# One pass of sums for the final norm and the next block's first norm, sums of three norms moved between other products, and constant matmuls in the gaps

## The chip, the cores and the metric

The kernel runs on one core of a Trainium2 chip, as one program. The metric is the time of one execution on the device in microseconds; the kernel before took 2152.0 us, median of three runs (2149.73 to 2152.05). The core has these engines: TensorE (matmuls), VectorE, ScalarE, GpSimd, and SyncE, which only issues transfers. Each works through its own queue in order, and they wait for each other on semaphores.

## The reference, cut to what matters

The reference is a chain of two small networks over 512 tokens of width 1024. The first has a state space layer, two gated feed-forward layers and a stick-breaking attention. The second has a softmax attention over the 512 tokens and 256 context tokens, and a Hyena layer. What is computed around the change:

```python
x = x + conv_ffn(rms_norm(x, norm_ffn[1]), ...)      # last layer of the first block
x = rms_norm(x, norm_final)                          # its final norm
# second block
h_lat = rms_norm_2(x, norm_w[0]) * (1 + scale) + shift      # scale, shift from ada_w, c
h_ctx = rms_norm_2(ctx, norm_w[0]) * (1 + scale_c) + shift_c
x = x + gate * attn_mixer(h_lat, h_ctx, ...)
h = rms_norm_2(x, norm_w[1]) * (1 + scale) + shift
x = x + gate * hyena_mixer(h, ...)
return rms_norm_2(x, final_norm_w)
```

Here `rms_norm(x, g) = x * rsqrt(mean(x*x) + 1e-6) * g`, over the width. All of it is float32.

## The kernel before, in words

The activations lie transposed: `X[:, k, :]` is feature tile k of 8 (128 features on the partitions, 512 tokens on the free axis). Names used below:

- A wide norm (names in `WIDE_NORMS`) has these steps. ScalarE squares the eight tiles of X. TensorE multiplies each with a matrix of ones; four small matmuls of 32 columns for each tile put the sums of the four token blocks into four strips of partitions of one PSUM bank. ScalarE takes the root of the sums (`rows_of`, 128 x 128), VectorE the reciprocal, TensorE broadcasts it to all partitions (`spread`, line 526, four matmuls that pick one row by a column of the identity), and VectorE multiplies each tile by it and by the gain.
- `sums(name, ks)` (line 477) issues the sums of some tiles, so that they can stand between other products; `norm(name)` (line 507) issues all eight, and for most wide norms `spread` too. `keep_clock(n)` (line 468) issues n matmuls of 256 constant columns, whose result nobody reads; float32 matmuls are two records each in the trace.
- Weights that are split into a high and a low part come in halves of 128 x 1024 (or 768). SyncE loads a half into `raw`, ScalarE writes the high part (`split_hi`, line 1227), GpSimd the low part (`split_lo`, line 1681), and `lin_split` or the down projection uses both. There are two buffers: split n waits until TensorE has read half n - 2.
- A feed-forward layer `ffn(l)` has 44 tiles of its up projection and then eight of its down projection (`down`, lines 724 to 726), each of which reads three halves, the third of 768 columns. With n counted from the layer's first half, halves 44 to 46 are those of m = 0, 47 to 49 those of m = 1, and so on. ScalarE issues its splits in a loop near line 1369; in layer 0 it puts squares for the norm `kv` between them.
- Behind the down projection of layer 1, TensorE issues `norm("final")`, `norm("nw0")` and `norm("ctx")`, one after the other, and then `lin("qa")` (line 543), which waits for the scaled and shifted tiles in `HA`. ScalarE and VectorE go through the same three norms in order. The context is loaded by GpSimd into `XC` once all of the down projection is done.
- Behind the tiles of `wo2` (the softmax attention's output) TensorE issues `norm("nw1")` and then the matmuls of the Hyena filters (line 1048). Behind the tiles of `wo3` it issues `norm("final2")`, and VectorE writes the output tiles, which SyncE stores in pairs.
- PSUM has eight banks, handed out in turn by `take`, which waits until the last reader of the bank has released it.

Of the kernel before, what the change touches and what calls it, by code (L numbers as in the profile page):

```python
# [27 lines left out]
P = 128  # L28
# [30 lines left out]
for _name, _w in (("mix0", 8), ("mix1", 8), ("ffn0", 8), ("ffn1", 8), ("kv", 8), ("final", 8), ("nw0", 8),  # L59
                  ("nw1", 8), ("final2", 8), ("conv0", 4 * FT), ("conv1", 4 * FT), ("adab0", 24), ("adab1", 24),  # L60
                  ("qn", 1), ("kn", 1), ("mq", 2), ("mkv", 1), ("hyw", 72), ("hyb", 24), ("skip", 16),
                  ("c", 16), ("fw", 3)):
    COLS[_name] = _n
    _n += _w
# [6 lines left out]
def build(nc, A, out):  # L71
    ctx = ExitStack()
    with ctx:
# [38 lines left out]
        def col(n, i=0, r=P):  # L112
# [13 lines left out]
            "rn_ready",  # L126
# [315 lines left out]
        R_RELEASE = {"final": ("h_ready", 16), "nw0": ("h_ready", 24), "ctx": ("h_ready", 32),  # L442
                     "final2": ("out_done", 8)}
        WIDE_NORMS = ("mix0", "ffn0", "kv", "ffn1", "final", "nw0", "ctx", "nw1", "final2")

        def sq_of(name, k):

            return bigv(P1 + k * L, L) if name in ("mix0", "ffn0", "ffn1") else sq[:, (k % 4) * L:(k % 4 + 1) * L]

        def rows_of(name):  # L450

            i, n = WIDE_NORMS.index(name), norm_src(name)[1]
            return rms[0:n // 4, (i % 2) * P:(i % 2 + 1) * P]
# [5 lines left out]
        def _(pe):  # L459
# [10 lines left out]
            def sums(name, ks):  # L470

                o = take(pe, ("norm", name)) if ks[0] == 0 else ps(("norm", name))
                for k in ks:
                    pe.wait_ge(S["sq_ready"], n_sq[0] + 1)
                    n_sq[0] += 1
                    for j in range(4):
                        i = pe.matmul(o[32 * j:32 * j + 32, 0:P], mat("ones")[:, 0:32],
                                      sq_of(name, k)[:, j * P:(j + 1) * P], start=k == 0, stop=k == KT - 1,
                                      skip_group_check=True)
                    if name == "kv" and k < KT - 1:  # L480
# [16 lines left out]
            def norm(name):  # L497

                src, n, m, _ = norm_src(name)
                keep_clock(3 if name == "nw0" else 0)  # L500
                o = take(pe, ("norm", name))
                for k in range(len(src)):
# [9 lines left out]
                    if k < len(src) - 1:  # L512
                        i.then_inc(S["sq_used"], 1)
                fills(i, ("norm", name))
                if name in WIDE_NORMS and name not in ("mix0", "ctx", "nw1"):
                    spread(name)

            def spread(name):

                key, r, n = ("rb", name), R_RELEASE.get(name), norm_src(name)[1]  # L520
                keep_clock(3 if name in ("final", "nw0", "final2") else 0)
                o = take(pe, key, release=r and (S[r[0]], r[1]))
                pe.wait_ge(S["rn_ready"], WIDE_NORMS.index(name) + 1)
                for j in range(n // P):
                    pick = mat("ident")[0:n // 4, 32 * j:32 * j + 1].broadcast_to([n // 4, P])
                    i = pe.matmul(o[:, j * P:(j + 1) * P], pick, rows_of(name), start=True, stop=True)
                fills(i, key)
# [179 lines left out]
            def ffn(l):  # L707
# [6 lines left out]
                for m in range(KT):  # L714
# [20 lines left out]
                    if l == 0 and m == 4:  # L735
                        sums("kv", range(4))
# [122 lines left out]
            norm("final")  # L859


            norm("nw0")
            norm("ctx")
            nh[0] += 8
            lat = lambda k: HA[:, k, LC:LA]
            lin("qa", A["in_q"], 2, lat, wait=h_wait, beside=lambda m: spread("ctx") if m == 1 else None)
            enter_halves([full(("down1", 7))])
            nh[0] += 8
            pe.wait_ge(S["h_ready"], nh[0] + 8)
            nh[0] += 8  # L870
            s, wp = panel(pe, A["in_kv"][0][:, :], KT)
            for seg, (a, b) in enumerate(((0, LC), (LC, LA))):
                key = ("ka", seg)
                o = take(pe, key)
                for k in range(KT):
                    i = pe.matmul(o[:, 0:b - a], wp[:, k, 0:P], HA[:, k, a:b], start=k == 0, stop=k == KT - 1)
                fills(i, key)
            for t2 in range(2):
                key = ("va", t2)
                o = take(pe, key)  # L880
                for t_ in range(3):
                    for k in range(KT):
                        t0 = (3 * t2 + t_) * P
                        i = pe.matmul(o[:, t_ * P:(t_ + 1) * P], HA[:, k, t0:t0 + P], wp[:, k, P:2 * P],
# [8 lines left out]
            for seg, (a, b) in enumerate(((0, LC), (LC, LA))):  # L893
                for what, c0, c1, r0 in (("ckv", 0, P, 0), ("kpe", P, 192, 64)):
                    key = (what, seg)
                    o = take(pe, key)
                    for k in range(KT):
                        i = pe.matmul(o[r0:r0 + c1 - c0, 0:b - a], wp[:, k, c0:c1], HA[:, k, a:b], start=k == 0,
# [116 lines left out]
            def hidden(m):  # L1015
                if m not in HID_BESIDE:
# [6 lines left out]

            enter_halves([full(("s", 39))])
            lin_split(lambda t: ("wo2", t), A["attn_w_out"], 8, lambda k: pe.wait_ge(S["g_hi"], k + 1),
                      lambda k: pe.wait_ge(S["g_lo"], k + 1), beside=hidden, x_base=32, h=H_PARTS["wo2"])
# [3 lines left out]
            norm("nw1")  # L1030
# [86 lines left out]
            def convolve(t):  # L1117
# [11 lines left out]
                if t in BACK_AT:  # L1129
# [8 lines left out]
                      lambda k: pe.wait_ge(S["z_lo"], k + 1), x_base=40, h=H_PARTS["wo3"])  # L1138
            norm("final2")
# [31 lines left out]
        def _(act):  # L1171
# [66 lines left out]
            def row(name, k):  # L1238
                x_wait(k)
                gained(name, k)  # L1240
                if name == "kv" and k >= 4:
# [3 lines left out]
            def root(name):  # L1245
                act.preload_act_table_set("sqrt_and_others")
                act.wait_ge(*full(("norm", name)))
                frees(act.activation(rows_of(name), ps(("norm", name))[:, 0:P], ACT.Sqrt, bias=eps, scale=1.0 / D),
                      ("norm", name))
                n_x[0] += 8  # L1250
                n_used[0] += 7 * (name == "kv")
# [84 lines left out]
            def ffn(l):  # L1336
# [31 lines left out]
                gate_hi(FT - 1)  # L1368
                for n in range(n0 + 2 * FT + 2, n0 + HALVES):
# [68 lines left out]
            norm("final", ready=x_wait)  # L1438
            n_x[0] += 8
            norm("nw0", ready=lambda k: act.wait_ge(S["h_ready"], 8 + k + 1))  # L1440
            act.wait_ge(S["ctx_in"], 16)
            norm("ctx")
            def lat_parts(ks):

                for k in ks:
                    act.wait_ge(S["h_ready"], 16 + k + 1)
# [94 lines left out]
            for t in range(6):  # L1541
                split_hi(HALVES_AT["wo2"] + t + 2)
                if t == 3:
                    hidden(0)
            hidden(1)
            act.wait_ge(S["hid_ready"], 2)
            norm("nw1", ready=x_wait)
            n_x[0] += 8
# [74 lines left out]
            norm("final2", ready=x_wait)  # L1623
# [3 lines left out]
        def _(pool):  # L1627
# [188 lines left out]
        def _(dve):  # L1816
# [263 lines left out]
            def ada_finish():  # L2080
# [3 lines left out]
                for l in range(2):  # L2084
# [11 lines left out]
                    own()  # L2096

# [26 lines left out]
            def ffn(l):  # L2124
# [44 lines left out]
                def finish(m):  # L2169
                    if m == 0:  # L2170
                        ada_reduce(46)
                        ada_reduce(47)
                        ada_finish()
                add_x(f"down{l}", beside=finish if l else beside, factor=8 + 16 * l, then=None if l else "kv")
# [75 lines left out]
            norm("final", lambda k: col("final", k), lambda k: X[:, k, :])  # L2250
            dve.wait_ge(S["h_ready"], 16)
            norm("nw0", lambda k: adac(0, 1, k), lambda k: HA[:, k, LC:LA], shift=lambda k: adac(0, 0, k))
            norm("ctx", lambda k: adac(0, 1, k, 1), lambda k: HA[:, k, 0:LC], shift=lambda k: adac(0, 0, k, 1))
# [142 lines left out]

            add_x("wo2", lambda m: adac(0, 2, m), beside=hidden)
# [245 lines left out]
def layouts(i):  # L2643
# [54 lines left out]
    for q, n in enumerate(("hy_freq_2", "hy_ffn_b1_2", "hy_ffn_b2_2")):  # L2698
# [10 lines left out]
        "c": np.stack([_fm(g("c_2")[0]), _fm(g("c_ctx_2"))], axis=2).reshape(P, 16), "fw": fw,  # L2709
    }  # L2710
# [18 lines left out]
```

## Time and profile before

| | |
|---|---|
| median of three runs | 2152.0 us (2149.73 to 2152.05) |
| the profiled execution | 2150.77 us |
| its span, first to last instruction | 2149.0 us |
| TensorE busy (matmul) | 2067.6 us, 96% |
| VectorE busy | 1349.7 us, 63% |
| ScalarE busy | 816.1 us, 38% |
| GpSimd busy | 780.0 us, 36% |
| mean granted clock of TensorE | 0.991 |
| share of TensorE in the chain that ended last | 85% |

Times in the profile are microseconds from the first instruction. A row of a timeline has the start, the duration, the engine (PE is TensorE, DVE is VectorE, ACT is ScalarE, POOL is GpSimd, SP is SyncE), the line of the kernel, the operation, what it writes and reads, how many instructions are merged in it, and in brackets how long the engine had been idle before and who ended that. Matmuls overlap, so durations of two that follow each other add up to more than the time that they take.

### The profile page before, as it was taken

Reading aid. Unit: us, or ns where it says so; the run is one execution under the profiler, and the core shown is the slowest. Engines: PE = TensorE matmul, PEld = TensorE weight load, DVE = VectorE, ACT = ScalarE, POOL = GpSimd, SP = SyncE. Lnnn points to the kernel's source line nnn. Section 1 sums busy time; section 2 is a strip of 40 time slices with the busy share of each in tenths; the row PEclk is TensorE's granted clock in tenths of the full one; section 3 lists DMA queues with packets and bytes.
Section 4 is the critical chain, followed back from the end, with each engine's and each line's share of the span. In section 5 each row is a group of like instructions: output and inputs, shape, how many; then the busy total and the mean of one; then the engine's idle time right before and its main releaser. Section 6 shows DMA issues by size and latency. Waiting matters only on the chain.

```text
span 2149.0 us, 28157 instructions
## 1 busy us (share of the span) xinstructions
PE 2067.6 (96%) x11066; PEld 1606.5 (75%) x11066; DVE 1349.7 (63%) x2324; ACT 816.1 (38%) x1185; POOL 780.0 (36%) x470
## 2 busy tenths in 40 slices
PE   7949999999999999999999999899999999999998
PEld 6847788888778877788888884675877646777786
DVE  8563399995647368578886014338775774477752
ACT  3414333333234268433333123255664342322222
POOL 6714455654545531244444430023000332311232
PEclk9979999999999999999999999999999999999999
DMA  5032344443335431144443333013001214122221
GB/s 190 2 45 87 100 138 137 138 147 110 122 122 137 107 80 30 50 128 146 147 145 96 97 113 111 22 49 86 2 21 57 101 79 156 70 78 79 108 77 61
DMA packets 58147, 202.69 MB, mean 94 GB/s; under 512 B 10649, under 2 KB 11849, under 8 KB 54335
## 3 DMA queue, kind: packets, MB, share of 16 engines
q1 hardware_dynamic: 40464, 157.25, 23.1%
q0 software_dynamic: 13824, 42.47, 6.5%
q10 hardware_dynamic: 3728, 1.18, 0.3%
q8 instruction: 88, 1.44, 0.3%
q14 instruction: 43, 0.35, 0.0%
HBM read 179.37 MB, written 10.49 MB: 88 GB/s over the span
## 4 chain that ended last, share of the span: by engine, by line
PE 85%; DVE 7%; ACT 4%; POOL 2%; issue 1%; DMA 1%; SPq 0%; DVEq 0%; ACTq 0%; POOLq 0%
PE psum L674 15%; PE psum L681 15%; PE psum L675 15%; PE psum L724 3%; PE psum L725 3%; PE psum L726 3%; PE psum L1110 3%; PE psum L1068 3%; PE psum L1095 2%; PE psum L996 2%; PE psum L974 2%; PE psum L964 2%; PE psum L563 2%; POOL w_lo L1681 1%; PE psum L543 1%
## 5 line engine op out<-in xcount | busy, mean ns | idle before, releaser
L1681 POOL TENSOR_TENSOR w_lo<-raw,w_hi 128x1024 fp32r<-128x1024 f32 (+1 forms) x224 | 566.6, 2530 | 821.3 <-ACT w_hi L1227 821.1
L1227 ACT ACTIVATE w_hi<-raw 128x1024 fp32r<-128x1024 f32 (+1 forms) x224 | 233.8, 1045 | 837.4 <-PE psum L681 643.5
L674 PE MATMUL psum<-h_hi,w_hi 128*128 128x512 f32 x800 | 319.1, 399 | 1.6 <-ACT h_hi L1321 1.0
L675 PE MATMUL psum<-h_hi,w_lo 128*128 128x512 f32 x800 | 311.7, 390 | 0.0
L681 PE MATMUL psum<-h_lo,w_hi 128*128 128x512 f32 x800 | 197.9, 389 | 0.0
L674 PE MATMUL psum<-f_lo,w_hi 128*128 128x512 f32 x480 | 189.6, 395 | 2.3 <-POOL w_lo L1681 2.2
L675 PE MATMUL psum<-f_lo,w_lo 128*128 128x512 f32 x480 | 187.2, 390 | 0.0
L674 PEld LDWEIGHTS psum<-h_hi,w_hi 128*128 128x128 f32 x800 | 150.3, 188 | 38.5 <-ACT h_hi L1321 3.3
L675 PEld LDWEIGHTS psum<-h_hi,w_lo 128*128 128x128 f32 x800 | 150.3, 188 | 32.1 <-issue 2.2
L681 PEld LDWEIGHTS psum<-h_lo,w_hi 128*128 128x128 f32 x800 | 150.0, 188 | 31.3 <-issue 0.2
L724 PE MATMUL psum<-f_hi,w_hi 128*128 128x512 f32 x352 | 138.2, 393 | 0.6
L725 PE MATMUL psum<-f_hi,w_lo 128*128 128x512 f32 x352 | 137.2, 390 | 0.0
L1217 ACT ACTIVATE big<-psum 128x384 f32<-128x384 f32 (+3 forms) x158 | 78.0, 535 | 128.9 <-PE psum L974 47.9
L681 PE MATMUL psum<-f_lo,w_hi 128*128 128x512 f32 x496 | 124.1, 390 | 0.0
L681 PEld LDWEIGHTS psum<-f_lo,w_hi 128*128 128x128 f32 x496 | 92.8, 188 | 19.5 <-issue 0.4
L674 PEld LDWEIGHTS psum<-f_lo,w_hi 128*128 128x128 f32 x480 | 90.1, 188 | 22.6 <-issue 2.4
L675 PEld LDWEIGHTS psum<-f_lo,w_lo 128*128 128x128 f32 x480 | 90.2, 188 | 18.2
L2151 DVE SCALAR_TENSOR_TENSOR ffn_buf<-scr,cols,ffn_buf 128x511 f32<-128x511 f32 x44 | 71.9, 1633 | 43.5 <-ACT ffn_buf L1356 43.4
L726 PE MATMUL psum<-f_lo,w_hi 128*128 128x512 f32 x224 | 87.2, 389 | 0.0
L724 PEld LDWEIGHTS psum<-f_hi,w_hi 128*128 128x128 f32 x352 | 66.1, 188 | 17.0 <-POOL w_lo L1681 2.7
L725 PEld LDWEIGHTS psum<-f_hi,w_lo 128*128 128x128 f32 x352 | 66.1, 188 | 13.1
L1835 DVE RECIPROCAL rms<-rms 128x512 f32<-128x512 f32 (+1 forms) x9 | 27.0, 2997 | 76.4 <-ACT rms L1206 76.4
(439 smaller groups left out, 4107.9 us busy)
## 6 DMA issues: line engine op xcount, KB each, us to landing
raw<-in_ffn_w_up SPq DMA_DIRECT2D x88, 512.0 KB, 3.6
raw<-in_ffn_w_down SPq DMA_DIRECT2D x32, 512.0 KB, 3.5
raw<-in_hy_in SPq DMA_DIRECT2D x32, 512.0 KB, 5.7
ffn_buf<-in_ada_w POOLq DMA_DIRECT2D x28, 512.0 KB, 5.0
sq<-in_ada_w POOLq DMA_DIRECT2D x20, 512.0 KB, 5.3
raw<-in_ssm_w_glu SPq DMA_DIRECT2D x16, 512.0 KB, 3.6
spec<-big SPq DMA_DIRECT2D x8, 1024.0 KB, 3.9
big<-spec SPq DMA_DIRECT2D x8, 1024.0 KB, 4.8
```

Of the source, the lines that this page charges most:

```text
L674: pe.matmul(o, hi[:, k, :], h_of(k), start=k == 0, stop=False)
L675: pe.matmul(o, lo[:, k, :], h_of(k), start=False, stop=False)
L681: i = pe.matmul(o, hi[:, k, :], l_of(k), start=False, stop=k == KT - 1)
L724: pe.matmul(o, hi[:, k, :], FHI[:, kk, :], start=kk == 0, stop=False)
L725: pe.matmul(o, lo[:, k, :], FHI[:, kk, :], start=False, stop=False)
L726: i = pe.matmul(o, hi[:, k, :], flo(l, kk), start=False, stop=kk == FT - 1)
L1068: i = pe.matmul(o, tab[:, 2 * par + t, f * P:(f + 1) * P], FE[u % 2][:, a // 2, 2 * par + t, :], start=t == 0, stop=t == 1)
L1110: i = pe.matmul(o[:, par * 256:par * 256 + 256], YW[:, f, 2 * q + par, c * P:(c + 1) * P], tab[:, f, par * 256:par * 256 + 256], start=f = ...
L1217: frees(act.activation(dst, ps(key) if src is None else src, func, **kw), key)
L1227: act.activation(w_parts(n)[0], raw[:, (n % 4) * HALF:(n % 4) * HALF + w], ACT.Copy).then_inc(S["w_hi"], 1)
L1681: pool.tensor_tensor(lo, raw[:, (n % 4) * HALF:(n % 4) * HALF + w], hi.bitcast(F32), ALU.subtract) \
L2151: step(STT(g[:, 1:L], z[:, 0:L - 1], col(f"conv{l}", FT + m), g[:, 1:L], ALU.mult, ALU.add))
```

## The change

It has five parts.

1. The sums of the final norm and of `nw0` come from one pass. The scaled activations are x·r·g with r the reciprocal root of the mean of x² and g the gain of the final norm; their own norm needs the sum of x²(g² + 1e-6) instead of x². So each strip of 32 columns of the sums' other operand is half ones and half g² + 1e-6 (`SUM_COLS`, made by VectorE in `ada_finish`), and one root with one of two constants in each row gives both. The gain of the final norm is multiplied into the scale of `nw0`. `qa` gets x times the second factor; the final norm's own result is written to X later, beside `qa`, for the residual.
2. The squares and sums of this norm, and of `nw1` and `final2`, are put between the products of the down projection, of `wo2` and of `wo3`. The last tile's sum stays behind them.
3. The norm of the context moves into the down projection of layer 1. GpSimd issues its load after its half of split 49, ScalarE squares the context after its own half of split 49, TensorE sums it after m = 2 and broadcasts after m = 3, VectorE scales it beside m = 4. It stays in `XC`, and the key and value projections read it there.
4. The shift of the tokens' tiles goes from VectorE to ScalarE.
5. Ten constant matmuls stand ahead of the last tile's sum in each of the three places, and six instead of three ahead of the broadcast of `nw0` and `final2`.

```diff
+        SPACED = ("kv", "nw0", "nw1", "final2")
             def spread(name):
-                keep_clock(3 if name in ("final", "nw0", "final2") else 0)
+                keep_clock(6 if name in ("nw0", "final2") else 0)
...
+                    if m == 4:
+                        sums("nw0" if l else "kv", range(4))
+                    if m >= 5 and l:
+                        sums("nw0", (m - 1,))
+                    if m == 2 and l:
+                        norm("ctx")
+                    if m == 3 and l:
+                        spread("ctx")
...
             ffn(1)
-            norm("final")
-            norm("nw0")
-            norm("ctx")
+            keep_clock(10)
+            sums("nw0", (KT - 1,))
+            spread("nw0")
-            lin("qa", A["in_q"], 2, lat, wait=h_wait, beside=lambda m: spread("ctx") if m == 1 else None)
+            lin("qa", A["in_q"], 2, lat, wait=h_wait, beside=lambda m: spread("final") if m == 1 else None)
...
-            norm("nw1")
+            sums("nw1", (KT - 2,))
+            keep_clock(10)
+            sums("nw1", (KT - 1,))
...
-            norm("final2")
+            sums("final2", (KT - 2,))
+            keep_clock(10)
+            sums("final2", (KT - 1,))
+            spread("final2")
```

On ScalarE, behind the up projection of each layer and, further down, behind the down projection:

```diff
                 gate_hi(FT - 1)
+                if l:
+                    act.preload_act_table_set("sqrt_and_others")
                 for n in range(n0 + 2 * FT + 2, n0 + HALVES):
                     split_hi(n)
                     m = (n - n0 - 2 * FT) // 3
-                    if l == 0 and (n - n0 - 2 * FT) % 3 == 2 and m:
-                        row("kv", m - 1)
+                    if (n - n0 - 2 * FT) % 3 == 2 and m:
+                        if l and m == 1:
+                            context_squares()
+                        row("nw0" if l else "kv", m - 1)
+                        if l and m == 3:
+                            context_root()
...
-            norm("final", ready=x_wait)
-            norm("nw0", ready=lambda k: act.wait_ge(S["h_ready"], 8 + k + 1))
-            act.wait_ge(S["ctx_in"], 16)
-            norm("ctx")
+            row("nw0", 7)
+            root("nw0")
+            for k in range(KT):
+                act.wait_ge(S["lat_scaled"], k + 1)
+                act.activation(HA[:, k, LC:LA], HA[:, k, LC:LA], ACT.Identity, bias=ada[:, 2 * k:2 * k + 1]) \
+                    .then_inc(S["h_ready"], 1)
```

`context_squares` waits for the load of the context (`ctx_in`) and squares its eight tiles of 256 columns. `row` waits for the tile of X, and from the fifth on for the sum that frees its buffer, and squares it. On GpSimd:

```diff
                 split_lo(HALVES_AT["ffn1"] + n)
+                if n == 2 * FT + 5:
+                    pool.wait_ge(*full(("up1", 2 * FT - 1)))
+                    pool.dma_start(XC[:, :, :], A["ctx"][:, :, :]).then_inc(S["ctx_in"], 16)
...
-            for m in range(8):
-                pool.wait_ge(*full(("down1", m)))
-            pool.dma_start(XC[:, :, :], A["ctx"][:, :, :]).then_inc(S["ctx_in"], 16)
+            pool.wait_ge(*full(("norm", "nw0")))
```

## Rows read from the trace of the kernel before

**Rows 1.** Timeline of TensorE between the down projection and `qa`.

```profile
1286.31 1.08 PE L507 MATMUL psum<-sq,mats 128*32 128x128 f32 x32
...
1291.09 1.13 PE L526 MATMUL psum<-rms,mats 128*128 128x128 f32 x8
...
1304.94 14.95 PE L543 MATMUL psum<-big,ring 128*128 128x512 f32 x32
```

**Rows 2.** Timeline of VectorE and of ScalarE in the same stretch.

```profile
1287.14 0.69 DVE L2038 TENSOR_TENSOR X<-scr,X 128x512 f32<-128x512 f32 x1
1290.00 0.95 DVE L1832 RECIPROCAL rms<-rms 128x128 f32<-128x128 f32 x1 [2.16 <-ACT rms L1206]
1292.26 5.36 DVE L1847 SCALAR_TENSOR_TENSOR X<-X,cols,psum 128x512 f32<-128x512 f32 x8 [1.31 <-PE psum L526]
...
1289.60 0.37 ACT L1206 ACTIVATE rms<-psum,small 128x128 f32<-128x128 f32 x1 [0.55 <-PE psum L507]
1293.10 1.23 ACT L1194 ACTIVATE sq<-X 128x512 f32<-128x512 f32 x2 [1.84 <-DVE X L1847]
```

**Rows 3.** The chain that ended last (start, us, what), in `qa`.

```profile
1305.01 14.88 PE psum L543 x32
...
1320.53 13.93 PE psum L543 x32
```

**Rows 4.** Timelines of ScalarE, GpSimd, TensorE and VectorE in layer 1's down projection.

```profile
1174.28 0.83 ACT L1227 ACTIVATE w_hi<-raw 128x768 fp32r<-128x768 f32 x1
...
1187.04 0.84 ACT L1227 ACTIVATE w_hi<-raw 128x768 fp32r<-128x768 f32 x1 [4.38 <-PE psum L726]
1192.48 1.06 ACT L1227 ACTIVATE w_hi<-raw 128x1024 fp32r<-128x1024 f32 x1 [4.59 <-PE psum L726]
...
1277.82 1.28 ACT L1186 ACT_TABLE_LOAD   x1
1279.11 2.20 ACT L1194 ACTIVATE sq<-X 128x512 f32<-128x512 f32 x4
...
1175.19 1.84 POOL L1681 TENSOR_TENSOR w_lo<-raw,w_hi 128x768 fp32r<-128x768 f32 x1 [5.46 <-ACT w_hi L1227]
...
1193.61 2.40 POOL L1681 TENSOR_TENSOR w_lo<-raw,w_hi 128x1024 fp32r<-128x1024 f32 x1 [3.81 <-ACT w_hi L1227]
...
1177.08 0.50 PE L724 MATMUL psum<-f_hi,w_hi 128*128 128x512 f32 x1
...
1196.50 0.69 DVE L2036 TENSOR_TENSOR scr<-psum,rms 128x512 f32<-128x512 f32 x1 [13.47 <-PE psum L726]
```

**Rows 5.** Context: issues of GpSimd (count, KB, us to landing), then ScalarE's squares.

```profile
Hb<-in_ctx POOLq DMA_DIRECT2D x1, 1024.0 KB, 5.2
big<-in_rope POOLq DMA_DIRECT2D x1, 1024.0 KB, 7.2
...
1300.51 1.33 ACT L1194 ACTIVATE sq<-Hb 128x256 f32<-128x256 f32 x4
```

**Rows 6.** Timeline of TensorE: sums of four tiles inside layer 0's down projection.

```profile
586.30 1.08 PE L477 MATMUL psum<-sq,mats 128*32 128x128 f32 x32
```

**Rows 7.** Timeline of TensorE between `wo2` and the filters.

```profile
1698.59 1.08 PE L507 MATMUL psum<-sq,mats 128*32 128x128 f32 x32
...
1701.74 1.12 PE L1048 MATMUL psum<-big 65*128 65x512 f32 x2
```

**Rows 8.** Timelines of TensorE and VectorE behind `wo3`.

```profile
2134.61 1.08 PE L507 MATMUL psum<-sq,mats 128*32 128x128 f32 x32
...
2140.56 5.35 DVE L1847 SCALAR_TENSOR_TENSOR X<-X,cols,psum 128x512 f32<-128x512 f32 x8 [1.31 <-PE psum L526]
```

**Rows 9.** Timeline of TensorE: eight constant matmuls ahead of the attention scores.

```profile
769.28 3.62 PE L468 MATMUL psum<-mats 128*128 128x256 f32 x16
```

**Rows 10.** Busy time by stretch; the number before the last two is the granted clock.

```profile
1297.00:1303.00 6.00, 5.52 (x44) 4.13 (x46) 1.72 (x3) 4.24 (x8) 0.00 (x0) 0.72 0.00 1
```

More of the change, by code:

```diff
@@ L1544, in _ @@
                     hidden(0)
+                if t:
+                    row("nw1", t - 1)
             hidden(1)
             act.wait_ge(S["hid_ready"], 2)
-            norm("nw1", ready=x_wait)
-            n_x[0] += 8
+            for k in range(5, KT):
+                row("nw1", k)
+            root("nw1")
             def spectrum_odd(u, f):
@@ L1622, in _ @@
                 split_hi(HALVES_AT["wo3"] + t + 2)
-            norm("final2", ready=x_wait)
+                if t:
+                    row("final2", t - 1)
+            for k in range(5, KT):
+                row("final2", k)
+            root("final2")
         @block.gpsimd
@@ L2096, in ada_finish @@
                     own()
+                fv = cols[:, COLS["final"]:COLS["final"] + 8]
+                step(TT(ada[:, 16:32:2], ada[:, 16:32:2], fv, ALU.mult))
+                step(dve.memset(SUM_COLS[:, :, 0:16], 1.0))
+                weights_ = SUM_COLS[:, :, 16:32]
+                fb = fv.rearrange("p (k a) -> p k a", a=1).broadcast_to([P, KT, 16])
+                step(TT(weights_, fb, fb, ALU.mult))
+                own()
+                step(TS(weights_, weights_, EPS, None, ALU.add))
+                own()
             def norm_split(name, gain, shift, ks, r):
@@ L2173, in finish @@
                         ada_finish()
+                    if m == 3:
+                        dve.wait_ge(*free(("norm", "ctx")))
+                        dve.reciprocal(rows_of("ctx"), rows_of("ctx")).then_inc(S["rn_ready"], 1)
+                    if m == 4:
+                        dve.wait_ge(*full(("rb", "ctx")))
+                        for k in range(KT):
+                            step(STT(XC[:, k, :], XC[:, k, :], adac(0, 1, k, 1), ps(("rb", "ctx"))[:, 0:LC], ALU.mult,
+                                     ALU.mult))
+                            own()
+                            TS(XC[:, k, :], XC[:, k, :], adac(0, 0, k, 1), None, ALU.add).then_inc(S["ctx_ready"], 1)
                 add_x(f"down{l}", beside=finish if l else beside, factor=8 + 16 * l, then=None if l else "kv")
@@ L2248, in _ @@
             ffn(1)
[L2250 to L2253, printed above, removed]
+            dve.wait_ge(*free(("norm", "nw0")))
+            dve.reciprocal(rows_of("nw0"), rows_of("nw0")).then_inc(S["rn_ready"], 1)
+            dve.wait_ge(*full(("rb", "nw0")))
+            for k in range(KT):
+                STT(HA[:, k, LC:LA], X[:, k, :], adac(0, 1, k), ps(("rb", "nw0")), ALU.mult, ALU.mult) \
+                    .then_inc(S["lat_scaled"], 1)
+            dve.wait_ge(*full(("rb", "final")))
+            for k in range(KT):
+                STT(X[:, k, :], X[:, k, :], col("final", k), ps(("rb", "final")), ALU.mult, ALU.mult) \
+                    .then_inc(S["x_normed"], 1)
             for k in range(KT):
```

91 lines of the change are left out of this document (58 added, 33 removed).

## The prediction

> **What bounds the kernel now.** I read three things in this order: the page's share of each engine, then the timeline of TensorE, ScalarE and VectorE in the three places that the change touches, then the waits and the DMA rows behind them. The page's first part has TensorE far ahead of the others, and outside the gaps it runs matmul after matmul. So each product put into its stream is paid in full, and only a gap of TensorE can be won back.
>
> There are three gaps. Gap A lies between the last product of the second feed-forward layer's down projection and the first one of `qa`. Sums start at 1286.31 and `qa` at 1304.94: 18.6 us [rows 1]. In it three norms run after each other: last residual 1287.14, root 1289.60, reciprocal 1290.00, eight scalings from 1292.26; then squares from 1293.10 on, and all of it again [rows 2]. Gap B follows `wo2`: sums from 1698.59, filters from 1701.74, 3.15 us [rows 7]. Gap C is the tail: sums from 2134.61, last scalings from 2140.56 [rows 8].
>
> **Prices.** Four sums of squares (32 records) take 1.08 us beside the down projection of layer 0 [rows 6]. I take 1.1 us for a block of four, 0.27 for one in a row of them, and 0.38 for one alone between other products. A constant matmul (`keep_clock`) is two records: 16 records take 3.62 us [rows 9]. That's 0.226 each, and 0.216 if the tail of the last one is taken off; I take 0.216, so ten of them are 20 x 0.216 = 4.3 us and six are 2.6 us.
>
> **Gap A shortened.** Sums 0 to 6 of the joint norm are done before it. TensorE starts ten constants at 1286.31 and is through at 1290.6. The last square isn't what it waits for: X is there at 1287.83 [rows 2], the square 0.7 us later, at 1288.5. The last sum then ends at 1291.1, root at 1291.2 (before 1289.60), reciprocal done at 1291.2 + 0.40 + 0.95 = 1292.55. But six constants run from 1290.9 to 1293.5, so the broadcast starts 0.8 us later than it could, and VectorE starts to scale 1.17 us after it (1292.26 less 1291.09 [rows 1, 2]), at 1294.7. First tile scaled +0.84 (1293.10 less 1292.26 [rows 2]), shifted by ScalarE +0.6 (a square of the same tile takes 1.23 / 2), TensorE +0.15 (my estimate of the hand-over): `qa` starts at 1296.3. The gap goes from 18.6 to 10.0: -8.65 us. The first 32 records of `qa` took 14.88 us and the next 32 took 13.93 [rows 3]; the first were paced by VectorE, which scaled and shifted each tile. With the shift on ScalarE that ends: -1.0. The broadcast of `final` (eight records) stands in `qa` for that of the context (four): +0.4.
>
> **What gap A is paid with.** All of this lies in the down projection of layer 1, in TensorE's stream.
> - Sums of the joint norm: a block of four (1.1) and three alone (1.1); context: 32 records of sums (1.1) and a broadcast of four records (0.6, half of the 1.13 of eight [rows 1]). Sum +3.9.
> - The table load on ScalarE moves from after the last weight split (1277.82, 1.28 us [rows 4]) to before the split that starts at 1174.28. GpSimd's half of that split ends at 1177.03 and TensorE takes it at 1177.08 [rows 4], so there's no slack: +1.3. Behind the load queue the splits, and for them GpSimd and TensorE wait. The Trainium skill (ScalarE: Activation LUTs, What ACT_TABLE_LOAD costs) counts a drain of 1.38 us on top of each load. In this trace the next operation starts 1.29 us after the load does [rows 4], so there is none; by the page it would be +2.7 instead of +1.3.
> - The context's load. GpSimd issues it after its half of split 49 (the third of m = 1), and ScalarE waits for it right behind its own half of the same split. ScalarE's half starts at 1187.04 and ends at 1187.88; the next split is due at 1192.48, so there's 4.6 us of room [rows 4]. GpSimd's half, 1.84 us for the same width [rows 4], ends at 1189.8. The load took 5.2 us from issue to landing beside others [rows 5], so it lands at 1195.0. The eight squares of the context take 8 x 0.33 = 2.65 us [rows 5], the square of x 0.6: ScalarE gets to split 50 at 1198.3, not 1192.48. Then 1.06 + 2.40 us of splitting [rows 4]: weights ready at 1201.8. TensorE wants them when m = 1 ends, at 1196.4 (VectorE takes its result at 1196.50 [rows 4]). That's a hole of 5.4 us on the path: +5.4. Queued behind the waiting ScalarE are splits 50 and 51; GpSimd and TensorE wait for these, VectorE for m = 2. It isn't won back: TensorE has no gap left in the down projection. The bounds: nothing in the trace is a megabyte from GpSimd faster than these 5.2, and the load issued beside it took 7.2 [rows 5], which makes a hole of 7.4; below, I let half of the wait be hidden by an order that I don't see. The Trainium skill (DMA: Bandwidth & Descriptors, Anatomy of one DMA) gives 2.0 us plus the bytes at 436 GB/s, an estimate of 4.4 us for this megabyte; by it the hole would be 4.6.
> - TensorE's clock. In the gap before, the granted clock was 0.72 over the 6 us from 1297 to 1303 [rows 10], after TensorE had waited for square after square. That is 0.28 x 6 = 1.7 us of full-speed work lost. A hole of 5.4 us is a longer rest than those waits, so I expect one fall to 1.2 GHz behind it, at the same price: +1.7. The other bound is 0.
> - VectorE's norm of the context (one reciprocal and sixteen short operations) falls into VectorE's waits of over 13 us for each m [rows 4], and the four small operations added to `ada_finish` as well; cost 0, bound +0.5 should they slow GpSimd's splits.
>
> Sum A: -8.65 - 1.0 + 0.4 + 3.9 + 1.3 + 5.4 = +1.3, and +3.0 with the clock.
>
> **Gap B.** In `wo2` four sums (1.1) and one (0.38) go in beside tiles 5 and 6. After tile 7 two sums (0.55), ten constants (4.3) and the last sum (0.3) run, and nothing in that row waits for an engine: X is there 0.85 us after the tile ends, its square 0.7 later, long before the constants are through. Filters start 1.5 + 0.55 + 4.3 + 0.3 = 6.65 us after 1698.59 instead of 3.15 [rows 7]: +3.5. The root and its table load lie beside filters, as before. Filters are TensorE's own work, so it passes on.
>
> **Gap C.** The same up to the last sum: 6.65 us after 2134.61 [rows 8]. Broadcast: six constants (2.6) instead of the 1.6 of the root and reciprocal, then 1.17 to the first scaling. 2134.61 + 6.65 + 2.6 + 1.17 = 2145.0 instead of 2140.56 [rows 8]: +4.45. The eight scalings and the stores follow unchanged. Root's table load (1.28) is hidden by the constants.
>
> **Sum.** A +3.0, B +3.5, C +4.45: +10.95 us; +9.3 without the fall of the clock. The profiled execution took 2150.77 us, 1.2 below the median of the runs, 2152.0. I add the sum to the median: 2163.0 us.
>
> **Rivals.**
> - No fall of the clock: 2161.3 us. For it: TensorE is dense right up to the hole and right behind it. Against: the fall after 1297 came where it was never idle for as long. The Trainium skill (TensorE: Matmul & The Clock Gate, HAM oscillation) says that rests between bursts of matmuls bring the slow clock back; by it the fall comes, as I forecast.
> - The context is there in time: if the load starts early enough to land within ScalarE's 4.6 us of room less 3.25 of squares, the hole and the fall go: +3.9 us, 2155.9. It decides at a landing by 1189.2. GpSimd is still splitting then, so only an error of mine in the order would bring it. A hole half as long would give 2158.
> - The drain of a table load: 2163.0 + 1.4 = 2164.4. The row of 1.29 us speaks against it.
> - Not slower: constants take only time that TensorE would wait. It decides in all three gaps at the last sum: if ten constants were over by the last square, 1.55 us after the last product in B and C and 2.2 in A, I take off 2.1 + 0.8 in A, 3.3 in B and 4.35 in C, 10.55 in all. Then 2163.0 - 10.55 = 2152.5, and without the fall of the clock 2150.8. For that a record would have to take 0.08 us, and it takes 0.216 [rows 9]. For faster, the hole must be missing too: about 2145.
> - The change doesn't do what it says (a value waited for earlier than I read from the code). That would show as a wait not named here, and add time.
>
> **How the numbers follow.** Forecast with the fall of the clock 0.42; without it 0.24; context in time or nearly so 0.13; drain or a longer load 0.06; constants hidden 0.07; hidden with no hole 0.04; other, slower 0.04. A measurement can tell about 0.2%, which is 4.3 us. Faster 0.05 (the last of the hidden ones, and a bit). Same 0.15 (hidden constants, and half of the case at 2155.9). Slower 0.80. For the range I go from 2155 up, which leaves out both hidden cases, to 2167 (the load at 7.2 us, 0.5 from GpSimd, and some more).
>
> **What would show it.** After: a wait of ScalarE for `Hb` of some 7 us behind split 49 and of TensorE for `w_lo` of 5.4 us at the start of m = 2; granted clock below 1 just behind it; 1.3 us of wait where m = 0's third part starts; `keep_clock` with 114 records instead of 54; in B and C 20 constants' records before the last sum, in A and C 12 before the broadcast, which waits for nothing; `qa` 10.0 us after the down projection; first scaling of C 10.4 us after the last product's sums start. I'm wrong if ScalarE isn't held at the context, if constants cost under 0.2 us a record, or if the down projection takes less than 8 us longer.

## The result and the profile after

The changed kernel took 2166.5 us, median of four runs (2164.7 to 2169.7), against 2152.0 for the kernel before beside it: ratio 1.0076, 95% interval 1.0064 to 1.0088. It is slower: the two medians differ by 14.4 us, and the ratio, taken on 2152.0 us, makes it 16.4. Forecast were 11. The profiled execution took 2166.99 us, its span is 2165.2 us, and it stands 16.2 us above the one before.

I compare the two traces by shift: how much later the same event comes. VectorE takes each result of the down projection as soon as it is there, so its rows are a clock for that stage. In before, these came at 1181.61 (m = 0), 1196.50 (m = 1, [rows 4]), from then on every 14.99 us, and at 1286.42 for m = 7. The row of m = 2 there:

```profile
1211.49 0.69 DVE L2036 TENSOR_TENSOR scr<-psum,rms 128x512 f32<-128x512 f32 x1 [13.57 <-PE psum L726]
```

In the kernel after (timeline of VectorE; start, duration, engine, line, operation, in brackets the idle time and who ended it):

```profile
1184.44 0.69 DVE L2094 TENSOR_TENSOR scr<-psum,rms 128x512 f32<-128x512 f32 x1 [0.59 <-PE psum L737]
1199.33 0.69 DVE L2094 TENSOR_TENSOR scr<-psum,rms 128x512 f32<-128x512 f32 x1 [13.47 <-PE psum L737]
1223.14 0.69 DVE L2094 TENSOR_TENSOR scr<-psum,rms 128x512 f32<-128x512 f32 x1 [22.39 <-PE psum L737]
...
1240.19 0.69 DVE L2094 TENSOR_TENSOR scr<-psum,rms 128x512 f32<-128x512 f32 x1 [6.86 <-PE psum L737]
...
1256.01 0.69 DVE L2094 TENSOR_TENSOR scr<-psum,rms 128x512 f32<-128x512 f32 x1 [4.98 <-PE psum L737]
1272.21 0.69 DVE L2094 TENSOR_TENSOR scr<-psum,rms 128x512 f32<-128x512 f32 x1 [14.78 <-PE psum L737]
1287.75 0.69 DVE L2094 TENSOR_TENSOR scr<-psum,rms 128x512 f32<-128x512 f32 x1 [14.13 <-PE psum L737]
1303.30 0.69 DVE L2094 TENSOR_TENSOR scr<-psum,rms 128x512 f32<-128x512 f32 x1 [14.13 <-PE psum L737]
```

The shift is 2.83 at m = 0 and m = 1, then 11.65, 13.72, 14.55, 15.77, 16.32 and 16.88. Of the first 2.83, 1.4 are there at the end of the up projection, ahead of all that the five parts of the change do: the two profiled executions differ from their start phase on. I leave these 1.4 out of the account by stages below, which then comes to 14.8 us. Whether they belong to the change is not shown. There is one profile of the kernel before, and its down projection starts at 1165.92; in the twelve profiles of changed kernels (this one and those of the experiments) it starts at 1165.96 to 1169.00, and the median of the twelve is 1167.4. The jump of 8.82 at m = 2 is the context. ScalarE waits for its load and TensorE for ScalarE and GpSimd (timelines of ScalarE, GpSimd and TensorE):

```profile
1198.75 2.56 ACT L1288 ACTIVATE Hb<-Hb 128x256 f32<-128x256 f32 x8 [8.04 <-DMA Hb<-in_ctx]
...
1201.73 1.99 ACT L1255 ACTIVATE w_hi<-raw 128x1024 fp32r<-128x1024 f32 x2
...
1192.58 0.57 POOL L1809 DMA_DIRECT2D Hb<-in_ctx  x1
1202.86 4.68 POOL L1738 TENSOR_TENSOR w_lo<-raw,w_hi 128x1024 fp32r<-128x1024 f32 x2 [9.71 <-ACT w_hi L1255]
...
1205.35 0.76 PE L735 MATMUL psum<-f_hi,w_hi 128*128 128x512 f32 x1 [6.06 <-POOL w_lo L1738]
```

Right behind the rest of 6.06 us TensorE's clock is at half, 1.2 GHz, for some 5.5 us (busy time by stretch; the number before the last two is the granted clock):

```profile
1202.00:1205.00 3.00, 0.00 (x0) 0.00 (x0) 0.00 (x0) 1.72 (x2) 2.14 (x1) 0.83 0.00 0
1205.00:1208.00 3.00, 2.65 (x6) 2.15 (x7) 0.00 (x0) 0.00 (x0) 2.54 (x2) 0.50 0.55 161
1208.00:1211.00 3.00, 3.00 (x9) 2.34 (x8) 0.00 (x0) 0.00 (x0) 0.00 (x0) 0.53 0.49 150
```

So of the 8.82 us, 6.06 are the hole (the rest of TensorE) and 2.76 the clock; from the stretches it is 0.5 x 2.65 + 0.47 x 3 = 2.7. In gap A TensorE no longer waits for anything but the first tile of `qa` (timeline of TensorE; it answers to [rows 1]):

```profile
1303.19 0.43 PE L490 MATMUL psum<-sq,ffn_buf 128*32 128x128 f32 x8
1303.55 4.58 PE L481 MATMUL psum<-mats 128*128 128x256 f32 x20
1308.06 0.43 PE L490 MATMUL psum<-sq,ffn_buf 128*32 128x128 f32 x8
1308.42 2.86 PE L481 MATMUL psum<-mats 128*128 128x256 f32 x12
1311.11 1.05 PE L537 MATMUL psum<-rms,mats 128*128 128x128 f32 x8
1313.85 2.38 PE L554 MATMUL psum<-big,ring 128*128 128x512 f32 x5 [1.69 <-ACT big L1490]
```

From the first sums there to `qa` it's 10.66 us instead of 18.63. But its two runs of constants last 7.2 us, and the last square was done at 1305.38 (1304.75 + 0.63, timeline of ScalarE), 2.7 us ahead of the sum that reads it. In B and C the same rows (against [rows 7] and [rows 8]):

```profile
1707.37 0.65 PE L490 MATMUL psum<-big,mats 128*32 128x128 f32 x16
1707.94 4.58 PE L481 MATMUL psum<-mats 128*128 128x256 f32 x20
1712.45 0.43 PE L490 MATMUL psum<-big,mats 128*32 128x128 f32 x8
1712.81 1.12 PE L1072 MATMUL psum<-big 65*128 65x512 f32 x2
...
2147.55 0.65 PE L490 MATMUL psum<-sq,mats 128*32 128x128 f32 x16
2148.12 4.58 PE L481 MATMUL psum<-mats 128*128 128x256 f32 x20
2152.64 0.43 PE L490 MATMUL psum<-sq,mats 128*32 128x128 f32 x8
2152.99 2.86 PE L481 MATMUL psum<-mats 128*128 128x256 f32 x12
2155.69 1.05 PE L537 MATMUL psum<-rms,mats 128*128 128x128 f32 x8
```

VectorE took the first result of `wo2` at 1658.14 before and takes it at 1665.16 now: shift 7.02. The row of before, then that of after:

```profile
1658.14 0.75 DVE L2042 SCALAR_TENSOR_TENSOR X<-psum,ada,X 128x512 f32<-128x512 f32 x1 [3.41 <-PE psum L681]
1665.16 0.75 DVE L2100 SCALAR_TENSOR_TENSOR X<-psum,ada,X 128x512 f32<-128x512 f32 x1 [3.47 <-PE psum L692]
```

Filters: 1712.81 against 1701.74, shift 11.07. First scaling in C: 2156.78 against 2140.56, shift 16.22. So A costs 7.02 - 1.4 = 5.6 us, B 4.05 and C 5.15 (0.06 of it from the stages between).

### The profile page after: what moved, and what is told of

Its sections match the earlier page's. It is cut to its first block, busy times and chain, and to the rows that moved or that the text cites. A ratio compares the mean times of both kernels' runs of the same rounds, so it can differ in the third digit from the quotient of the medians.

```text
span 2165.2 us, 28131 instructions
## 1 busy us (share of the span) xinstructions
PE 2077.6 (96%) x11062; PEld 1618.2 (75%) x11062; DVE 1355.5 (63%) x2319; ACT 813.3 (38%) x1182; POOL 779.4 (36%) x470
## 4 chain that ended last, share of the span: by engine, by line
PE 87%; DVE 5%; ACT 3%; POOL 1%; issue 1%; DMA 1%; ACTq 1%; SPq 0%; DVEq 0%; POOLq 0%
PE psum L685 15%; PE psum L692 15%; PE psum L686 15%; PE psum L735 3%; PE psum L737 3%; PE psum L736 3%; PE psum L1134 3%; PE psum L1092 3%; PE psum L1119 2%; PE psum L1013 2%; PE psum L991 2%; PE psum L981 2%; PE psum L574 2%; PE psum L1072 1%; PE psum L554 1%
```

## Experiments

The theory that they test: the loss is (1) the hole and the clock behind it, made by ScalarE's wait for the context's load, (2) constants that no wait covers, (3) a table load without slack, (4) the small sums between products. Ahead of each I give what is changed against the changed kernel, or against another version. e1 to e4, e5 to e8 and e9 to e11 were timed in three groups, each beside the kernel before, so times of different groups are compared by their ratios.

**e1_context_early.**

```diff
-                if n == 2 * FT + 5:
+                if n == 2 * FT + 2:
                     pool.wait_ge(*full(("up1", 2 * FT - 1)))
                     pool.dma_start(XC[:, :, :], A["ctx"][:, :, :]).then_inc(S["ctx_in"], 16)
```

> The changed kernel with one thing moved: GpSimd issues the context's load after its half of split 46 instead of after that of split 49, so about 14 us earlier. It should land near 1184, before ScalarE comes to the squares at 1190. Theory (ScalarE's wait for the load makes the hole, and the hole makes the clock fall): the hole of 6.1 us at the start of m = 2 and the 2.1 us of half clock behind it both go, 2166.5 - 8.2 = 2158.3 us, ratio to the kernel before 1.003. Rival (hole goes, the fall of the clock has another cause): 2160.4. Rival (the eight squares alone make ScalarE late, or the time is taken back in gap A): above 2163.

Measured: 2158.3 us, ratio to the kernel before 1.0032 (1.0022 to 1.0042). The timeline of ScalarE shows the eight squares directly behind the split, and the next split waits for TensorE only:

```profile
1189.96 0.84 ACT L1255 ACTIVATE w_hi<-raw 128x768 fp32r<-128x768 f32 x1 [4.38 <-PE psum L737]
1190.71 2.56 ACT L1288 ACTIVATE Hb<-Hb 128x256 f32<-128x256 f32 x8
...
1195.40 1.06 ACT L1255 ACTIVATE w_hi<-raw 128x1024 fp32r<-128x1024 f32 x1 [1.61 <-PE psum L737]
```

And the granted clock is 1.00 where it was 0.50 (busy time by stretch):

```profile
1205.00:1208.00 3.00, 3.00 (x15) 2.49 (x14) 0.00 (x0) 1.30 (x2) 1.85 (x1) 1.00 0.20 79
```

From m = 1 to m = 2 it takes 14.97 us instead of 23.81. The hole goes with the wait for the load, and nothing later takes the time back. The fall goes with the hole: e2 and e3, below, keep the hole (TensorE rests 5.96 and 6.03 us) and have the fall behind it too, and the ten other profiles, without the hole, have none at that place. The squares alone fit into ScalarE's room with 1.6 us to spare.

**e2_fewer_constants.**

```diff
-            keep_clock(10)
+            keep_clock(0)
...
-                keep_clock(6 if name in ("nw0", "final2") else 0)
+                keep_clock(3 if name in ("nw0", "final2") else 0)
```

(The first edit stands in all three places.)

> The changed kernel with the ten constant matmuls ahead of the last sum taken out in all three places, and three instead of six ahead of the broadcasts of nw0 and final2. Theory (they are on the path, nothing hides them): gap A -3.5 us (last sum can start at 1305.4 instead of 1308.1, and the reciprocal and not the constants sets the broadcast), B -3.1, C -4.1, 10.7 in all: 2155.8 us, ratio 1.002. Rival (the constants hold TensorE's clock, and without them it falls behind each gap, 2 us each in A and B; in C nothing follows): 2160. Rival (hidden by the last square anyway): 2166.

Measured: 2155.3 us, ratio 1.0021 (1.0012 to 1.0031). By segments of the trace, gap A takes 8.37 us instead of 10.66, B 1.93 instead of 5.44 and C 5.50 instead of 9.23: 9.5 us, where the theory had 10.7. A further 1.7 come from the norm behind `qa`, where TensorE's clock fell in the profile of the changed kernel and not in this one. I take that for chance (last section), and then it is in part luck that the time is so near the theory's 2155.8. In gap A the rival was partly right: TensorE rested 1.81 us and its clock fell, and the same six constant records took 2.93 us there, and 1.56 in C:

```profile
1305.13 0.60 PE L490 MATMUL psum<-sq,ffn_buf 128*32 128x128 f32 x8 [1.81 <-ACT sq L1272]
1305.66 2.93 PE L481 MATMUL psum<-mats 128*128 128x256 f32 x6
...
2141.64 1.56 PE L481 MATMUL psum<-mats 128*128 128x256 f32 x6
```

**e3_table_late.**

```diff
-                if l:
-                    act.preload_act_table_set("sqrt_and_others")
                 for n in range(n0 + 2 * FT + 2, n0 + HALVES):
                     split_hi(n)
+                    if l and n == n0 + 2 * FT + 2:
+                        act.preload_act_table_set("sqrt_and_others")
```

> The changed kernel with ScalarE's table load in the down projection of layer 1 moved behind split 46, where ScalarE waits for a buffer for some 5 us anyway. Theory (no slack ahead of split 46): -1.3 us, 2165.2 us; m = 1 ends 1.3 us earlier against the end of the up projection. Rival (it was hidden): 2166.5. A time alone can hardly tell these, the timeline can.

Measured: 2165.1 us, ratio 1.0063 (1.0046 to 1.008). The interval overlaps that of the changed kernel, so the time alone doesn't tell it, but the timeline of ScalarE does: the load lies in ScalarE's idle time, and TensorE no longer has the wait of 1.51 us for `w_lo` that it had at the third part of m = 0.

```profile
1174.67 0.83 ACT L1255 ACTIVATE w_hi<-raw 128x768 fp32r<-128x768 f32 x1
1175.52 1.28 ACT L1414 ACT_TABLE_LOAD   x1
1177.46 1.06 ACT L1255 ACTIVATE w_hi<-raw 128x1024 fp32r<-128x1024 f32 x1 [0.65 <-PE psum L737]
```

**e4_all_three**: the three edits together.

> The three edits together: context's load early, fewer constants, table load behind split 46. Theory (all costs add): 2166.5 - 8.2 - 10.7 - 1.3 = 2146.3 us, ratio 0.997, faster than the kernel before. Rival (clock falls behind gaps A and B without the constants): 2150 to 2151, ratio 0.9995.

Measured: 2144.8 us, ratio 0.997 (0.9958 to 0.9982). The costs add, and the rest of the change is a gain: gap A is down to 7.04 us. The clock didn't fall there, and the constants are seen to have cost 10.66 - 7.04 = 3.6 us in it, where e2's theory had 3.5. Run a second time, beside e9 and e10:

> The version with the three edits once more, on the chip of the two others, so that they can be compared directly: 2144.8 us, ratio 0.997. In its profile, whether TensorE's clock falls in gap A (it didn't before) and in the norm behind qa (it didn't before): if falls are chance, one of them may be there now; if they belong to the kernel, none.

Measured: 2145.2 us, ratio 0.998 (0.997 to 0.9989). Neither fall was there.

Four further versions start from this one and look at the small sums. None of their four intervals leaves out e4's ratio of 0.997, so what each edit brings is read from the traces alone.

**e5_groups.**

```diff
                     if m == 4:
                         sums("nw0" if l else "kv", range(4))
-                    if m >= 5 and l:
-                        sums("nw0", (m - 1,))
...
+            sums("nw0", (4, 5, 6))
             sums("nw0", (KT - 1,))
```

Likewise `sums("nw1", (4, 5, 6))` behind `wo2`, and the same for `final2`.

> The version with the three edits (context's load early, fewer constants, table load behind split 46; 2144.8 us), and in addition the sums of tiles 4 to 6 no longer stand alone between products but together behind the last product, where TensorE waits 1.8 us (gap A) or 0.9 us (B, C) for the last square. Theory (a sum alone between products costs 0.57 us, in the wait nothing): two of them go in the down projection (-1.15 us), one in wo2 and one in wo3 (-0.6 each): -2.3 us, 2142.5. Rival (the interruption's price is in the block of four, or the grouped sums delay the last one): 2144.8.

Measured: 2143.4 us, ratio 0.9969 (0.9957 to 0.998). By segments: m = 5 to m = 7 takes 1.13 us less, and gap A is the same 7.05, with 24 records inside the wait. One single less in `wo2` and in `wo3`: its last tile takes 5.44 us instead of 6.02. A fall of the clock behind `qa` took 1.7 of that again in the profiled run.

**e6_old_sums_bc**: `norm("nw1")` and `norm("final2")` with squares and sums behind the last product, as in the kernel before.

> The version with the three edits, and nw1 and final2 summed behind the last product as in the kernel before, no sums beside wo2 and wo3. Theory (spacing is a loss there: 1.23 us for the block of four and 0.59 for the single in the loop, and at the end it wins only 1.22 in B and 0.45 in C): B -0.6, C -1.4, together -2.0: 2142.8 us. Rival (spacing gains, as the last sum comes earlier): 2146 or more.

Measured: 2142.7 us, ratio 0.9967 (0.9955 to 0.9979). `wo2` from its first to its last tile takes 40.49 us against 42.31, so 1.82 us less; from the sums behind it to the filters 3.15 against 1.93. In C it's 5.96 against 5.50 and the 1.82. So it is 0.6 better in B and 1.36 in C, as expected. Its clock fell in gap A and behind `qa`.

**e7_groups_a_old_bc**: the edit of e5 in gap A and that of e6.

> The last two together: in gap A the sums of tiles 4 to 6 behind the last product, nw1 and final2 as in the kernel before. Theory: 2144.8 - 1.15 - 2.0 = 2141.7 us, ratio to the kernel before 0.9955. Rival as for these two: 2144 to 2146.

Measured: 2143.0 us, ratio 0.9969 (0.9956 to 0.9981): 0.4 below e5, 0.2 above e6 and 1.3 above the theory. The segments that the edits touch have the expected lengths, and the clock fell behind `qa` and once near 857 us. That the two gains add is shown by the segments, not by the times.

**e8_four_strips**: the context's squares are summed in four strips of 64 tokens.

```diff
-                        for j in range(n // P):
-                            i = pe.matmul(o[32 * j:32 * j + 32, 0:P], mat("ones")[:, 0:32],
-                                          sq_of(name, k)[:, j * P:(j + 1) * P], ...
+                        w = n // 4
+                        for j in range(4):
+                            i = pe.matmul(o[32 * j:32 * j + 32, 0:w], mat("ones")[:, 0:32],
+                                          sq_of(name, k)[:, j * w:(j + 1) * w], ...
```

> The version with the three edits, and the context's sums in four column strips of 64 tokens each instead of two of 128 (64 records of 64 columns instead of 32 of 128), its root and broadcast likewise. Theory (strips run side by side, two strips take 1.94 us for 32 records where four take 1.08): the context's sums take 1.0 us or so instead of 1.94: -1.0, 2143.8 us. Rival (each record has a fixed price of 0.03 us or more, and there are twice as many): 1.9 us or more for the sums, 2144.8 us. The timeline's row tells it, the time hardly.

Measured: 2143.6 us, ratio 0.9969 (0.9958 to 0.998). The timeline of TensorE decides it. First e4 (two strips):

```profile
1212.76 1.94 PE L519 MATMUL psum<-Hb,mats 128*32 128x128 f32 x32
1229.81 0.71 PE L537 MATMUL psum<-scr,mats 64*128 64x128 f32 x4
```

Then e8 (four strips):

```profile
1211.41 1.10 PE L520 MATMUL psum<-Hb,mats 128*32 128x64 f32 x64
1227.53 1.00 PE L539 MATMUL psum<-scr,mats 128*128 128x64 f32 x8
```

Twice as many records take little more than half the time; the broadcast's row is 0.3 longer. By VectorE's rows the stage with the sums is 0.84 us shorter (16.21 against 17.05) and the one with the broadcast 0.07 longer. A record takes 0.017 us there, so there is no fixed price of 0.03.

**e9_best**: everything that paid (edits of e1, e2, e3, e5 in gap A, e6 and e8).

> All that the traces showed to pay, in one: context's load early, table load behind split 46, no constants ahead of the last sums, sums of tiles 4 to 6 in gap A behind the last product, nw1 and final2 as in the kernel before, the context's sums in four strips of 64 columns. By segments of the traces against the version with the three edits: -1.1 in the down projection, -0.8 for the strips, -0.6 in B, -1.4 in C: 3.9 us less. Theory (segments add): 2144.8 - 3.9 = 2140.9 us, ratio to the kernel before 0.995. Rival (falls of TensorE's clock, which differ from run to run, take it): the same as that version, ratio 0.997.

Measured: 2141.8 us, ratio 0.9959 (0.9946 to 0.9971). Against e4, which ran beside it as e11 with 2145.2 us and ratio 0.998 (0.997 to 0.9989), it is 3.4 us less, where 3.9 were expected. The two intervals overlap by 0.0001.

**e10_best_keep**: constants back where a wait has room for them.

```diff
             sums("nw0", (4, 5, 6))
+            keep_clock(2)
             sums("nw0", (KT - 1,))
...
-                      beside=lambda m: norm(SMALL_NORMS[2]) if m else None,
+                      beside=lambda m: (keep_clock(4), norm(SMALL_NORMS[2])) if m else None,
```

> The same, with two constant matmuls (4 records, 0.9 us) in gap A inside the wait of 1.38 us for the last square, and four (8 records, 1.8 us) inside the wait of 2.30 us for a square in the norm of the latent queries behind qa, after which the clock fell in the kernel before and in most of the others for 3 us (1.7 us lost) and in two not. Theory (constants that fit into a wait cost nothing and keep the clock up): granted clock 1.00 in both places; between the same time and 1.7 to 2.6 us less than the kernel without them, 2138.5 to 2141. Rival (they delay what follows, or the clock falls all the same): as much more as they last, up to 2143.

Measured: 2141.15 us, ratio 0.9955 (0.9942 to 0.9967). Behind `qa` the clock had stayed up in three of the earlier profiles (e2, e4, e8), not two. Medians and intervals don't tell e10 from e9. The traces do, for one execution each. In e9 the clock fell at the start of `qa` and stayed up behind it, in e10 it fell in neither place, and the waits for the squares shrank by what the constants took (1.38 to 0.32 and 2.30 to 0.57 us); what follows starts no later. The stretch of e9:

```profile
1297.00:1300.00 3.00, 2.71 (x4) 1.19 (x5) 3.00 (x6) 3.00 (x6) 0.00 (x0) 0.56 0.31 131
```

The same place in e10:

```profile
1298.00:1301.00 3.00, 1.80 (x5) 0.87 (x6) 3.00 (x6) 2.67 (x5) 0.00 (x0) 1.00 0.59 249
```

And TensorE's timeline of e10, in gap A and in the norm behind `qa`:

```profile
1292.94 1.13 PE L479 MATMUL psum<-mats 128*128 128x256 f32 x4
1294.39 0.43 PE L488 MATMUL psum<-sq,ffn_buf 128*32 128x128 f32 x8 [0.32 <-ACT sq L1264]
...
1364.17 1.89 PE L479 MATMUL psum<-mats 128*128 128x256 f32 x8
1366.64 1.10 PE L521 MATMUL psum<-sq,mats 128*128 128x512 f32 x2 [0.57 <-ACT sq L1214]
```

From the context's sums to the first tile of `wo2` e10 took 434.9 us and e9 436.6. That constants which fit into a wait cost nothing is shown. That they kept the clock up is not: e4, e8 and e11 had no fall in either place without them. With 2141.15 us e10 has the lowest median, 25 us below the changed kernel and 0.45% below the kernel before.

## Why the prediction was right or wrong

The direction and each mechanism came as forecast: the hole, the fall of the clock behind it, constants that nothing hides, a table load without slack. The size did not. Forecast were +11.0 us; the medians differ by 14.4, and the ratio of 1.0076 makes it 16.4. The median, 2166.5 us, is 0.5 us inside the range of 2155 to 2167; the ratio on 2152.0 gives 2168.4 and is outside. That the median is just inside is luck: I had put the upper end there for a load of 7.2 us, and the load took 6.1.

The step that failed is the price of the hole in layer 1's down projection with the clock behind it: 5.4 + 1.7 = 7.1 us forecast, 6.06 + 2.76 = 8.82 measured, and of the two above all the clock. The next is the price of the context's sums, 1.1 us forecast and 2.07 measured. The forecast also has no term for the 1.4 us that the profile of the changed kernel is late by at the end of the up projection. If they belong to the change, they are most of what separates 14.8 from 16.4 us; their cause is open.

By the prediction's own steps, in us:

| step | forecast | measured |
|---|---|---|
| table load | +1.3 | +1.4 |
| hole | +5.4 | +6.06 |
| clock behind it | +1.7 | +2.76 |
| context's sums, broadcast | +1.1, +0.6 | +2.07, +0.83 |
| block of four sums in the down projection | +1.1 | +1.22 |
| singles there | 3 x 0.38 | 0.55, 0.56, the third in the gap |
| gap A | -8.65 | -7.97, with that third single |
| `qa` and behind it | -0.6 | -1.9 |
| A | +3.0 | +5.6 |
| B | +3.5 | +4.05 |
| C | +4.45 | +5.15 |
| sum, without the 1.4 of the start | +11.0 | +14.8 |

**Hole and clock, 1.7 us short.** The load took 6.1 us from issue to landing instead of the 5.2 of [rows 5]; I had it as the lower bound of a range up to 7.2 and took the end. The Trainium skill (DMA: Bandwidth & Descriptors, Anatomy of one DMA) gave an estimate of 4.4 us for it; this trace, with 6.1, is further from it than the one before with 5.2. The fall of the clock cost 2.76 us, not 1.7. I had carried over the 0.28 x 6 us of [rows 10], so 3.4 us at half clock; here the stretches give 0.17 x 3 + 0.50 x 3 + 0.47 x 3 = 3.4 us lost, 6.8 us at half clock, of which the last 5.5 or so were paid, the first still lay in the hole. In e2 and e3, with the same hole, the fall cost as much of the clock (3.4 us), so it goes with this place. Why it lasted twice as long as the other, no run tells. The Trainium skill (TensorE: Matmul & The Clock Gate, HAM oscillation) has the slow clock come back after rests between bursts; this trace agrees with one fall behind one rest. The rival without a fall is out, and so is the context in time: e1 is that case, made by hand, and it brought 8.2 us by the medians and 8.8 by the traces. That the medians meet e1's theory of 8.2 to the tenth is luck, for it had 2.1 us for the clock.

**Sums of the context, 1.0 us short.** I took 32 records to be 32 records. [rows 6] are four strips, the context has two, and e8 shows that the strips matter and not the records: what failed is the row that I priced it from. The trace of before had a row for the context's own 32 records in gap A, of twice the length, though TensorE's clock and ScalarE's squares stretched that one:

```profile
1302.74 2.26 PE L507 MATMUL psum<-sq,mats 128*32 128x128 f32 x32
```

**A single sum between products** costs 0.55 to 0.58 us, not 0.38. That is 0.4 in the down projection, 0.2 each in B and C. I had 0.38 as 0.27 and a bit, with no row for it. By the traces of e5 it costs that between products and nothing in a wait; what makes it dearer between products, no run tells.

**Constants.** The records took 4.51 us for 20 (1712.45 less 1707.94), 0.226 each, and I had shaved that of [rows 9] to 0.216: 0.2 us in each place. That they aren't hidden, but for the 0.9 us (B, C) and 1.8 us (A) that TensorE waits for the last square without them, is what e2 and e4 show; the rival with hidden constants is out.

**Table load.** 1.3 us forecast, and the row shows ScalarE's next operation 1.30 us behind the start of the load (1175.83 and 1177.13), and the load itself 0.02 us behind the end of the operation before it (1175.18 + 0.63). There is no drain on either side, against the Trainium skill (ScalarE: Activation LUTs, What ACT_TABLE_LOAD costs), which counts one of 1.38 us with each load. e3 puts it where it costs nothing.

**Behind `qa`, 1.3 us more gained than forecast.** `qa`'s first 32 records took 13.97 us (after, e1, e4) against 14.95 by the same view before [rows 1], as forecast. Another 1.0 us comes from the stage with the rotations: TensorE waited there for ScalarE's evacuation before, and does not now. The row of before:

```profile
1451.93 1.10 PE L913 MATMUL psum<-big,mats 128*128 128x512 f32 x2 [0.78 <-ACT big L1217]
```

The change takes fewer PSUM banks ahead of it, so banks fall to other tiles; that this is the cause is a guess, and no experiment was made on it.

**Of the signs that I named**, ScalarE's wait was 8.0 us (7), TensorE's 6.06 (5.4), the one at m = 0 1.51 (1.3), `keep_clock` has 114 records, `qa` comes 10.7 us behind the down projection (10.0). The down projection got 15.4 us longer, where under 8 would have made me wrong.

## What to carry to other kernels

An engine that waits for a transfer also holds back all that is queued behind the wait; issue the transfer early enough, or what the wait was to save is lost upstream (here 8.8 us, one index in a loop). Constant matmuls cost what they last beyond the wait that they stand in: 20 records of 4.5 us ahead of the last sum in B cost 3.5 us, as without them TensorE waits 0.93 us for the square there (e2), and those that fit into a wait cost nothing (e10); whether they were worth anything in these gaps is not shown. And small work moved off a gap into a dense stream isn't free: the gap with its wait for the last tile may have hidden it anyway, as with `nw1` and `final2` by the traces of e6.

## What I had not expected of the hardware

- The fall of TensorE's clock is no fixed property of a kernel. In the norm behind `qa`, TensorE rests 2.30 us before a square in every version but e10, and then the clock was at half for about 3 us in seven profiles (before, after, e1, e3, e5, e6, e7), and stayed up in five (e2, e4, e8, e9, e11); that is 1.7 us either way, between executions of kernels that are alike there. In gap A without the ten constants it fell after the same rest of 1.81 us in e2 and e6, and not in e4, e8 and e11; with a rest of 1.38 us there it fell in e9 and not in e5 and e7. Behind the rest of some 6 us in the down projection it fell in all three profiles that have it. And in e4 and e8 it was at half for some 7 us near 170 us, ahead of all that the edits touch, and there in no other profile. Differences of 2 us between single profiles say nothing before the clock has been looked at.
- Matmuls of 32 columns in four column strips run faster together than in two: 64 records of 64 columns took 1.10 us, and 32 records of 128 columns, as many columns in all, took 1.94.
